# Query and key projections of a hybrid encoder layer by seven block products instead of eight

### What is the reference?

```python
h = rms(x) * (1 + sc1[:, None]) + sh1[:, None]
proj = h @ p['w_in']                                   # (576 x 1024) @ (1024 x 3072)
qa, ka, va, qb, kb, vb = jnp.split(proj, IN_SPLITS, axis=-1)     # six groups of 512 columns
...
oa = sweep_queries(lambda qq, pp: diff_attention(qq, ka5, va_all, pp, kpos, lam), qa5, qpos)    # 4 heads
ob = sweep_queries(lambda qq, pp: stick_breaking(qq, kb_all, vb_all, pp, kpos), qb4, qpos)      # 8 heads
o = jnp.concatenate([rms(oa) * ..., rms(ob) * ...], axis=-1) @ p['w_out']
x = x + g1[:, None] * o
x = x + g2[:, None] * moe_ffn(h2, p)                   # 64 experts, top 6, one shared expert
```

### Which lines change?

The query and key groups come first (order 0, 1, 3, 4 of the six), the two value groups last. A query or key group is now a 2x2 block product: the weight group is cut into two halves of its model rows and two of its columns, `HT` into two halves of model rows and two of its token rows. Seven products of half blocks replace eight, 4 chunks x 2 column blocks each, so 56 matmuls of 128x128 over 288 rows in place of 64. VectorE forms four weight sums per group (128x1024 elements each) and, once, four sums of `HT` (128x1152 each); it combines the products from the banks by twelve fused multiply-adds of 128x288 per group, and ScalarE copies four banks of 128x288 per group. The sums lie in buffers that later hold the cached rows, so the loads of those wait for the last combination. Some semaphores are merged.

```diff
+        TC = [at(a_v + 4 * TH * i, 4, TH) for i in range(4)]
+        SB = [at(a_ckt, 4, 256), at(a_ckt + 1024, 4, 256), at(a_v + NT * D, 4, 256)]
+        UB = [at(a_tmp + 3584 + TH * c, TH) for c in range(2)]
+        WB = [at(a_tmp + 3584 + TH * (2 + c), TH) for c in range(2)]
+        QK = [(QT, 0, -DB ** -0.5), (KT, 0, 1.0), (QT, 4, DB ** -0.5), (KT, 4, 1.0)]
...
-        groups = [[(cols(in_v, n), 0, 512)] for n in range(6)]
+        SEQ = (0, 1, 3, 4, 2, 5)
+        groups = [[(cols(in_v, n), 0, 512)] for n in SEQ]
...
+                return (st_pe, 14 * (g - G_IN + 1)) if g - G_IN < 4 else (proj_done, 5 * (g - G_IN - 3))
...
+                if g == G_ADA:
+                    sp.wait_ge(st_pe, 56)
+                    sp.wait_ge(st_dve, 48)
                     sp.dma_start(CK[:, :, 0:512], cache_a_k[0, 0].rearrange("(j p) h d -> p j (h d)", p=P)).then_inc(ck_ld, 16)
...
-                    pool.wait_ge(proj_act, 10)
+                    pool.wait_ge(proj_act, 5)
                 else:
-                    pool.wait_ge(proj_dve, 15)
+                    pool.wait_ge(proj_dve, 5)
...
+            def product(out, left, right, c, first=True, each=None, ks=(0, 1, 2, 3)):
+
+                for k in range(4):
+                    if each:
+                        each(ks[k])
+                    last = pe.matmul(bank[out][:, 0:TH], left[:, k, c * P:c * P + P], right[:, k, :], start=(first and k == 0), stop=(k == 3), skip_group_check=True)
+                last.then_inc(st_pe, 1)
+
+            for i in range(4):
+                w = RING[i % 3]
+                if i:
+                    pe.wait_ge(ring_ld[i % 3], ring_count(i))
+                for c in range(2):
+                    if i:
+                        pe.wait_ge(st_dve, 12 * (i - 1) + 5 + c)
+                    product(c, w[:, 0:4, 0:256], HT[:, 0:4, 0:TH], c, each=ready if i == c == 0 else None)
+                for c in range(2):
+                    pe.wait_ge(st_act, 4 * i + 1 + c)
+                    product(c, w[:, 4:8, 0:256], HT[:, 4:8, 0:TH], c, first=False, each=ready if i == c == 0 else None, ks=(4, 5, 6, 7))
+                pe.wait_ge(st_s, 4 * i + (7 if i else 3))
+                for c in range(2):
+                    if i:
+                        pe.wait_ge(st_dve, 12 * (i - 1) + 8 + 2 * c)
+                    product(2 + c, SB[2], HT[:, 4:8, TH:T], c)
+                pe.wait_ge(st_s, 4 * i + (7 if i else 5))
+                for c in range(2):
+                    if i:
+                        pe.wait_ge(st_dve, 12 * (i - 1) + 11 + c)
+                    product(4 + c, SB[1], TC[1], c)
+                pe.wait_ge(st_s, 4 * i + (8 if i else 7))
+                for c in range(2):
+                    pe.wait_ge(st_act, 4 * i + 3 + c)
+                    product(c, w[:, 0:4, 256:512], TC[2], c)
+                for c in range(2):
+                    pe.wait_ge(st_dve, 12 * i + 2 + 2 * c)
+                    product(2 + c, SB[0], TC[0], c)
+                pe.wait_ge(st_s, 4 * i + 8)
+                for c in range(2):
+                    pe.wait_ge(st_dve, 12 * i + 1 + 2 * c)
+                    product(4 + c, w[:, 4:8, 256:512], TC[3], c)
...
+            for x in range(2):
+                g = 4 + x
+                pe.wait_ge(ring_ld[g % 3], ring_count(g))
                 w = RING[g % 3]
...
+                if x == 0:
+                    pe.wait_ge(st_dve, 48)
+                    pe.wait_ge(st_act, 16)
+                for t in range(NT):
+                    r = ROWS[t]
+                    if x:
+                        pe.wait_ge(proj_act, t + 1)
+                    for k in range(KC):
+                        if t < 4:
+                            last = pe.matmul(bank[t][:, :], HT[:, k, t * P:t * P + P], w[:, k, :], start=(k == 0), stop=(k == KC - 1))
+                        else:
+                            for y in range(2):
+                                last = pe.matmul(bank[4][y * TS:y * TS + TS, 0:256], HT[:, k, TP:T], w[:, k, 256 * y:256 * y + 256],
+                                                 start=(k == 0), stop=(k == KC - 1))
+                    last.then_inc(proj_done, 1)
...
+                        keys_back(x, t - 1)
+                keys_back(x, NT - 1)
...
+            for i, (dst, m, s) in enumerate(QK):
+                for c in range(2):
+                    if i:
+                        act.wait_ge(st_dve, 12 * (i - 1) + 11 + c)
+                    act.wait_ge(st_pe, 14 * i + 1 + c)
+                    act.activation(UB[c], bank[c][:, 0:TH], ACT.Copy, scale=s).then_inc(st_act, 1)
+                for c in range(2):
+                    act.wait_ge(st_pe, 14 * i + 3 + c)
+                    act.activation(dst[:, m + c, 0:TH], bank[c][:, 0:TH], ACT.Copy, scale=s).then_inc(st_act, 1)
+            for t in range(NT):
...
+            def s_sums(i):
+
+                w = RING[i % 3]
+                a11, a12, a21, a22 = w[:, 0:4, 0:256], w[:, 4:8, 0:256], w[:, 0:4, 256:512], w[:, 4:8, 256:512]
+                if i:
+                    dve.wait_ge(ring_ld[i % 3], ring_count(i))
+                    dve.wait_ge(st_pe, 14 * i)
+                else:
+                    for piece in in0_ld:
+                        dve.wait_ge(piece, 16)
+                def summed(out, x, y, op):
+
+                    n_s[0] += 1
+                    dve.tensor_tensor(out, x, y, op).then_inc(st_s, 1)
+                    dve.wait_ge(st_s, n_s[0])
+
+                summed(SB[0], a21, a22, ALU.add)
+                summed(SB[1], SB[0], a11, ALU.subtract)
+                summed(SB[2], a12, SB[1], ALU.subtract)
+                if i == 0:
+                    dve.wait_ge(ht_act, 4)
+                    dve.wait_ge(ht_dve, 4)
+                    summed(TC[0], HT[:, 0:4, TH:T], HT[:, 0:4, 0:TH], ALU.subtract)
+                    summed(TC[1], HT[:, 4:8, TH:T], TC[0], ALU.subtract)
+                summed(a21, a11, a21, ALU.subtract)
+                if i == 0:
+                    summed(TC[2], HT[:, 4:8, TH:T], HT[:, 0:4, TH:T], ALU.subtract)
+                    summed(TC[3], TC[1], HT[:, 4:8, 0:TH], ALU.subtract)
+
+            def added(out, src, s, to):
+
+                dve.scalar_tensor_tensor(out=out, in0=bank[src][:, 0:TH], scalar=s, in1=to, op0=ALU.mult, op1=ALU.add).then_inc(st_dve, 1)
+
+            n_s = [0]
+            for i, (dst, m, s) in enumerate(QK):
+                s_sums(i)
+                for c in range(2):
+                    dve.wait_ge(st_act, 4 * i + 1 + c)
+                    dve.wait_ge(st_pe, 14 * i + 7 + c)
+                    added(UB[c], 4 + c, s, UB[c])
+                    dve.wait_ge(st_dve, 12 * i + 1 + 2 * c)
+                    added(WB[c], 2 + c, s, UB[c])
+                for c in range(2):
+                    dve.wait_ge(st_pe, 14 * i + 9 + c)
+                    added(UB[c], c, s, UB[c])
+                dve.wait_ge(st_dve, 12 * i + 6)
+                for c in range(2):
+                    dve.wait_ge(st_pe, 14 * i + 11 + c)
+                    added(dst[:, m + c, TH:T], 2 + c, s, WB[c])
+                    added(dst[:, m + 2 + c, TH:T], 2 + c, s, UB[c])
+                for c in range(2):
+                    dve.wait_ge(st_pe, 14 * i + 13 + c)
+                    added(dst[:, m + 2 + c, 0:TH], 4 + c, -s, UB[c])
```

More of the change, by code:

```diff
@@ L206, in build @@
         STF = rt(NE + 2)
-        SB = rt(NE)
+        SBE = rt(NE)
         SL = rt(NT, NE)
@@ L253, in build @@
         proj_done, proj_act, proj_dve = map(sem, ("proj_done", "proj_act", "proj_dve"))
+        st_pe, st_act, st_dve, st_s = map(sem, ("st_pe", "st_act", "st_dve", "st_s"))
         kb_done, kb_evac, new_stored = map(sem, ("kb_done", "kb_evac", "new_stored"))
@@ L274, in build @@
                                   "ae_ready", "dn_done", "yo_ready", "hg_staged"))
-        gf_ld, yb_first, w6_ready, acc_ready, fin_sq, fin_ms, fin_rs, y_ready, y_stored, fin_x, init_ready, sc_clear, diag_ready, wsd_ld = map(
-            sem, ("gf_ld", "yb_first", "w6_ready", "acc_ready", "fin_sq", "fin_ms", "fin_rs", "y_ready", "y_stored", "fin_x",
-                  "init_ready", "sc_clear", "diag_ready", "wsd_ld"))
+        gf_ld, yb_first, w6_ready, acc_ready, y_ready, y_stored, fin_x, init_ready, sc_clear, diag_ready = map(
+            sem, ("gf_ld", "yb_first", "w6_ready", "acc_ready", "y_ready", "y_stored", "fin_x",
+                  "init_ready", "sc_clear", "diag_ready"))
         yb_ld = [sem(f"yb_ld{i}") for i in range(NT)]
@@ L302, in used @@
             if g < G_ADA:
-                return proj_done, 5 * (g - G_IN + 1)
+                return (st_pe, 14 * (g - G_IN + 1)) if g - G_IN < 4 else (proj_done, 5 * (g - G_IN - 3))
             return ada_done, ADA_FIRST + g - G_ADA + 1
@@ L412, in _ @@
             sp.wait_ge(dn_done, first + 1)
-            sp.dma_start(WSD, w_sd[0].rearrange("(f p) n -> p f n", p=P)).then_inc(wsd_ld, 16)
```

(55 more changed lines are left out.)

### Where does the old version spend its time?

How to read it: one execution, slowest core, us unless ns; L and a number is a source line. 1 busy time by engine, 2 the same in 40 slices (tenths; PEclk the granted TensorE clock), 3 DMA queues, 4 the chain that set the end, 5 groups by cost and what they waited for, 6 DMA issues and landing times.

```text
span 1168.7 us, 19371 instructions
## 1 busy us (share of the span) xinstructions
PE 1095.5 (94%) x6574; PEld 687.8 (59%) x6575; DVE 356.1 (30%) x902; ACT 274.4 (23%) x734; POOL 293.5 (25%) x494
## 2 busy tenths in 40 slices
PE   3999999988999999989999999999999999999984
PEld 1775676455766644766666656556656656656531
DVE  3200000176663223732222222222222222222455
ACT  3200100277573201401111111111111111111222
POOL 1000100100532000143344343333334333434200
PEclk9999999988995799999999999999999999999997
DMA  8912422131662000839999999999999999998392
GB/s 334 333 73 72 153 72 72 43 111 57 233 217 72 1 0 33 348 113 398 365 329 377 413 415 414 415 415 409 399 386 352 397 414 414 414 398 356 133 375 87
DMA packets 77649, 304.26 MB, mean 260 GB/s; under 512 B 13302, under 2 KB 15416, under 8 KB 59496
## 3 DMA queue, kind: packets, MB, share of 16 engines
q1 hardware_dynamic: 60696, 268.26, 58.8%
q0 software_dynamic: 16256, 33.08, 7.6%
q10 hardware_dynamic: 656, 2.36, 0.5%
HBM read 290.26 MB, written 33.82 MB: 277 GB/s over the span
## 4 chain that ended last, share of the span: by engine, by line
PE 80%; DMA 10%; DVE 3%; SPq 2%; issue 2%; POOL 1%; ACT 1%; ACTq 0%; POOLq 0%; DVEq 0%
PE bank L1029 24%; PE bank L1036 13%; PE bank L688 6%; PE bank L689 6%; PE bank L758 5%; PE bank L951 5%; DMA arena<-in_w_down 4%; PE bank L1022 3%; DMA arena<-y_rows 3%; DMA arena<-in_w_ada 2%; PE bank L897 2%; PE bank L1041 2%; PE bank L870 2%; PE bank L1103 1%; PE bank L846 1%
## 5 line engine op out<-in xcount | busy, mean ns | idle before, releaser
L1029 PE MATMUL bank<-arena 128*64 128x256 f32 x2880 | 330.6, 381 | 16.0 <-issue 8.5
L1029 PEld LDWEIGHTS bank<-arena 128*64 128x64 f32 x2880 | 247.2, 137 | 122.2 <-issue 66.6
L1036 PE MATMUL bank<-arena 128*64 128x512 f32 x728 | 176.3, 601 | 1.5 <-DVE arena L1783 0.6
L1789 DVE COPY arena<-bank 128x512 f32<-128x512 f32 x90 | 62.2, 692 | 326.4 <-PE bank L1022 326.4
L1355 ACT COPY arena<-bank 128x128 f32<-128x128 f32 x90 | 23.9, 266 | 406.9 <-PE bank L1041 406.9
L556 POOL DMA_INDIRECT arena<-h_rows,arena x93 | 98.3, 1057 | 82.6 <-POOL arena L553 79.1
L564 POOL DMA_INDIRECT y_rows<-arena x91 | 93.3, 1025 | 85.8 <-POOL arena L561 78.4
L688 PE MATMUL bank<-arena 128*128 128x288 f32 x320 | 103.9, 407 | 0.3 <-DVE arena L1504 0.3
L689 PE MATMUL bank<-arena 128*128 128x288 f32 x320 | 103.7, 406 | 0.0
L1783 DVE COPY arena<-bank 128x512 f32<-128x512 f32 x91 | 62.9, 692 | 102.1 <-PE bank L1036 102.1
L1036 PEld LDWEIGHTS bank<-arena 128*64 128x64 f32 x728 | 52.1, 136 | 67.2 <-issue 66.4
(11 more groups left out here) (282 smaller groups left out, 1091.9 us busy)
## 6 DMA issues: line engine op xcount, KB each, us to landing
arena<-in_w_gate SPq DMA_DIRECT2D x64, 1024.0 KB, 13.4
arena<-in_w_up SPq DMA_DIRECT2D x64, 1024.0 KB, 16.8
arena<-in_w_down SPq DMA_DIRECT2D x64, 1024.0 KB, 16.5
arena<-in_w_ada SPq DMA_DIRECT2D x8, 2048.0 KB, 8.1
arena<-in_w_in SPq DMA_DIRECT2D x5, 2048.0 KB, 11.2
arena<-y_rows SPq DMA_DIRECT2D x3, 3072.0 KB, 16.6
arena<-in_w_ada SPq DMA_DIRECT2D x8, 1024.0 KB, 18.0
arena<-in_w_out SPq DMA_DIRECT2D x2, 2048.0 KB, 10.2
```

The lines of the kernel that those rows point to most:

```text
L1029: last = pe.matmul(bank[0][n * SLOT:n * SLOT + SLOT, 0:2 * P].rearrange("p (g f) -> p g f", f=P), HGT[:, k % 4, k // 4, :], w[:, :, n * P: ...
L1036: last = pe.matmul(bank[3][n * SLOT:n * SLOT + SLOT, :], AE[:, f, :], DN[j][:, f, 512 * n:512 * n + 512], start=(f == 0), stop=(f == 1))
L1789: dve.tensor_copy(hgt, bank[1][:, :]).then_inc(hgt_ready, 1)
```

### How fast was the old version?

| | |
|---|---|
| median of 3 runs | 1164.44 us (1164.41 to 1164.94) |
| profiled execution | 1170.5 us, span 1168.7 us |
| PE busy | 1095.5 us, 94% of the span |
| DVE / ACT / POOL busy | 356.1 / 274.4 / 293.5 us |
| HBM | 290.26 MB read, 33.82 MB written |

### What did the forecast say?

The in-projection was taken as bound by the PE: 15.4 us of saved matmuls less 1.6 us exposed gives 13.8 us, 1150.6 us in all. Predicted was 1150.5 us, with a range of 1146.5 to 1157 us.

### What happened to the run time?

Faster: a run takes 1.4% less time than it did.

The changed kernel took 1146.4 us, the median of 4 runs (1144.09 to 1152.54), against 1164.43 us (1162.3 to 1164.94) of the kernel before: a ratio of 0.9859, 95% interval 0.9832 to 0.9886.

The account below looks back on a forecast made before the run.

Parts of the forecast that it names:

- The cause of the gain: In-projection: bound by the PE at 0.48 us per 288-row matmul without gaps, so shortening this stage shortens the kernel.
- The saved matmuls: Query and key groups of the in-projection: 8 matmuls fewer in each of four groups, 32 x 0.48 = 15.4 us.
- The sums and combinations on VectorE: In-projection groups: three weight sums, 4.5 us, fit under 7.7 us of matmuls; twelve combinations cost about 6 of 27 us.
- What stays exposed: In-projection: about 0.6 us for one combination before the value groups, perhaps 1 us of waits starting the first group.
- the 1.6 us of the sum: In-projection: the exposed time taken off the saving, 15.4 - 1.6 gives 13.8 us.
- The order of the groups: In-projection: value groups, 13.73 us for their first 16 matmuls, keep their work and only move, with key turns and stores.
- The time: Whole kernel: 1150.5 us, range 1146.5 to 1157; chances 0.92 faster, 0.04 the same, 0.04 slower.
- The rival: In-projection: added waits drop the clock to 0.90, costing 19 us, about 1170 us in all; chance of slower 0.04.

### Why was the prediction right, and where its size was off?

**The cause of the gain: shown.** The changed kernel is 14.7 to 18.0 us faster (1146.4 against 1164.43 us in the first four runs, 1150.21 against 1164.93 us in four later ones), because the in-projection has 32 matmuls of 128x128 weights over 288 rows less and is bound by the PE. The stage is 191.5 us long in both traces of the kernel before and 176.9 us in both of the changed one. With all sums and combinations kept and one product of each group run twice, which puts the 32 matmuls back, the stage took 192.4 us and the kernel 1165.14 us, a ratio of 1.0006 (0.9982 to 1.003) to the kernel before.

**The saved matmuls, forecast at 32 x 0.48 = 15.4 us: right.** Running 32 more cost 192.4 - 176.9 = 15.5 us.

**The sums and combinations on VectorE hidden behind the PE: right.** The forecast was 1.5 us for a weight sum and 4.5 us for the three that a group's third product waits for, under a cover of 7.7 us. They measured 1.224 us and 3.7 us under 7.8 us. The four input sums of the first group were put at 1.7 us each and took 1.358 us each. Both forecasts were too high: they scaled up 0.77 us for 512 elements, from a row of multiplications by a broadcast factor and not of additions. The combinations took 12 x 0.456 = 5.5 us of each group, forecast at about 6 from two other rows, of which the one read as 0.59 us for 384 columns mixes in 512 columns (384 alone took 0.551 us). Between the products the PE had no wait at all. The Trainium skill's page "VectorE: DVE Perf Modes" gives (N + 151) / 0.96 ns for a float32 addition of two tensors, in the section on the TRN2 errata; that makes 1224 ns for 1024 elements and 1357 ns for 1152, and this trace agrees with 1224 and 1358 ns.

**What stays exposed, forecast at 0.6 us behind the last product and 1 us at the start of the first group: the first right, the second missed.** The PE waited 0.60 us for the last combination. At the start it waited 0.3 us, as it had before, and no more: the first product needs only half of the chunks and its second column block reuses them, so the sums had 16 matmuls' time there as well. The whole cost of what was added and moved is the 192.4 us of the stage with the 32 matmuls put back less the 191.5 us before, 0.9 us against the 1.6 us of the sum, and the stage gained 14.7 us where 13.8 us were forecast.

**The order of the groups, forecast to change nothing: nearly right.** With the value groups last and eight products per group the kernel took 1166.14 us, a ratio of 1.0011 (0.9986 to 1.0036) to the kernel before. Its stage was 192.7 us, about 1 us longer than before, 0.96 us of it a wait ahead of the value groups. The stores and loads that moved with them show no effect.

**The time, forecast at 1150.5 us with a range from 1146.5 us: 0.3 us off in the later runs, 4.1 us too high in the first four, whose 1146.4 us lie 0.1 us under the range.** The 0.3 us is luck in part: the stage gained 0.9 us more than forecast, and the kernel before took 0.5 us more in those runs. The sum held terms of the in-projection alone and put any difference behind it at nothing. Of the 4.1 us, 0.9 us is the stage, which gained 14.7 us and not 13.8 us. The other 3.2 us are no part of the stage. Behind the in-projection the traces differ by the granted clock, and not by kernel; the last sums of one trace of the kernel before also hold a wait of 3.06 us for a load.

In the first pair of traces the kernel before took 172.8 us from the end of the in-projection, the turn of the first cached keys, to the out-projection and the changed one 167.7 us; in the second pair it was 166.7 us and 171.5 us. Where that stretch was the longer, 16 matmul records of the first stick-breaking scores took 4.47 and 4.64 us, where it was the shorter 2.43 us, for both kernels. With eight products in the new order and with the repeated product the same stretch took 172.0 and 171.9 us and the scores 4.61 and 4.64 us, so four of the six traces had the lower clock. The mean granted clock of a whole run points the same way. Over 19 runs of the kernel before, a straight line falls by 0.73 us for each 0.001 of clock. The first four runs of the changed kernel had a mean clock of 0.9710, the later four 0.9675. I estimate 2.6 us from that, and their mean times differ by 2.65 us (1147.36 and 1150.01 us). Single runs lie up to 4 us off the line, and how often each kernel meets the lower clock was not settled, so that it makes up the 3.2 us is argued and not shown. The stage's 14.7 us lie inside the interval of the first runs, which 1164.43 us turns into 13.3 to 19.6 us.

**The rival, a clock that falls to 0.90 in the in-projection and a time of 1170 us: did not happen.** The granted clock was 1.00 in every group of the products. It supposed that added waits break the PE's work, and the only new wait was 0.6 us.

### What carries over to other kernels?

Where a stage is bound by the PE with VectorE idle beside it, a 2x2 block product with seven products can save nearly its full eighth of the matmuls, here 14.7 us where an eighth of 256 x 0.485 = 124 us is 15.5 us, if the sums of a group fit under its first products (3.7 us under 7.8 us) and the combinations follow one or two products behind. Check that from the mean times of additions of the same shape before building it, and order the products so that the first ones need no sum. Judge such a change by the length of its stage in two traces of each kernel, which repeated to a tenth of a us here, since the total moved by several us with the clock of a stage that the change doesn't touch.

### What did the runs show of the hardware?

- The granted clock of the heads is not a property of the kernel. The same 16 records of 64x256 took 2.43 us in one trace and 4.47 or 4.64 us in another, for the old and the new kernel alike. In the traces with 4.47 and 4.64 us the granted clock fell to 0.50 within 5 us ahead of these records, shortly after 2 us in which the PE was busy for 1.21 us. The same dip, 1.20 and 1.21 us in 2 us, stands in the two traces with 2.43 us, and there the clock stayed at 1.00. The ratio of 1.8 to 1.9 is near that of the two levels, 2.4 and 1.2 GHz. That the PE's default is the lower of two levels and that activity releases it is what the Trainium skill's page "TensorE: Matmul & The Clock Gate" says in its Part 1; the traces agree as far as the two levels go.
- The clock stayed at 1.00 through 108.9 us of dense float32 products, with VectorE adding and the weights loading beside them.
- A fused multiply-add of 288 elements with one operand in a bank took 456 ns, 4 ns more than the plain scaled copy out of a bank before (452 ns): on VectorE the addition came nearly free with the copy out of the bank.
